# First-part weights of a mixed attention, convolution and expert layer: float32 pieces through two staging buffers, cast on chip, instead of casting DMAs

**Trace summary.** The page is one execution under the profiler, slowest core; times in us unless marked ns, Lnnn a source line. Parts: engine busy times, 40 slices in busy tenths (PEclk is TensorE's granted clock), DMA queues, the critical chain, the costliest instruction groups (busy, mean ns, idle before and its releaser), DMA issues.

```text
span 1912.6 us, 34389 instructions; the slowest of 8 cores (1776.8 to 1912.6 us)
## 1 busy us (share of the span) xinstructions
PE 1293.3 (68%) x9858; PEld 857.1 (45%) x9858; DVE 829.3 (43%) x1877; ACT 642.4 (34%) x1262; POOL 727.7 (38%) x1067
## 2 busy tenths in 40 slices
PE   3688888788788878878878771667676667663000
PEld 2366566566566656656655550333333333331000
DVE  3245545545555555545544442233333333334356
ACT  1334544444443444444434320223233333331000
POOL 4342433433343343333334214455555555551000
PEclk9799998999999999999999895888888888897555
DMA  9996865976967786696687652755857476645999
GB/s 198 187 143 129 101 102 87 104 113 86 131 81 99 111 96 110 95 125 87 89 100 86 85 101 71 270 188 183 263 180 253 133 272 217 235 144 173 307 336 371
DMA packets 86083, 298.37 MB, mean 156 GB/s; under 512 B 25709, under 2 KB 29166, under 8 KB 80000
## 3 DMA queue, kind: packets, MB, share of 16 engines
q0 software_dynamic: 47936, 167.48, 44.3%
q1 hardware_dynamic: 33360, 111.91, 26.5%
q10 hardware_dynamic: 4608, 16.78, 2.1%
HBM read 389.99 MB, written 143.16 MB: 279 GB/s over the span
## 4 chain that ended last, share of the span: by engine, by line
PE 46%; issue 12%; DVE 11%; DMA 11%; another core or an unknown queue 7%; ACT 6%; POOL 5%; SPq 1%; DVEq 1%; ACTq 0%; POOLq 0%
PE ps L415 9%; PE ps L583 7%; DMA arena<-y_scr 6%; PE ps L439 5%; PE ps L602 5%; PE ps L325 4%; PE ps L336 3%; POOL arena L1319 2%; DMA arena<-h_scr,arena 2%; PE ps L429 2%; PE ps L364 2%; DMA arena<-w_in 2%; PE ps L426 2%; PE ps L305 1%
## 5 line engine op out<-in xcount | busy, mean ns | idle before, releaser
L415 PE MATMUL ps<-arena 128*128 128x256 bf16 x2048 | 274.5, 290 | 70.8 <-DVE arena L934 64.2
L415 PEld LDWEIGHTS ps<-arena 128*128 128x128 bf16 x2048 | 208.6, 104 | 113.3 <-issue 76.9
L1341 POOL TENSOR_TENSOR arena<-arena 128x256 bf16<-128x256 f32 x128 | 92.2, 725 | 381.1 <-DVE arena L990 378.6
L583 PE MATMUL ps<-arena 128*128 128x512 bf16 x768 | 217.3, 432 | 0.9 <-issue 0.9
L602 PE MATMUL ps<-arena 128*128 128x512 bf16 x384 | 117.5, 435 | 136.9 <-ACT arena L846 103.7
L742 ACT ACTIVATE arena<-ps 128x512 bf16<-128x512 f32 x128 | 76.4, 597 | 282.7 <-PE ps L415 224.4
L1244 DVE SCALAR_TENSOR_TENSOR arena<-arena,ps 128x256 f32<-128x256 bf16 x96 | 40.5, 422 | 298.8 <-ACT arena L856 209.8
L1442 POOL DMA_INDIRECT arena<-web_scr,arena x96 | 94.8, 987 | 197.1 <-PE ps L602 148.6
L990 DVE SCALAR_TENSOR_TENSOR arena<-arena,ps 128x512 f32<-128x512 bf16 x128 | 87.8, 688 | 126.9 <-PE ps L429 124.9
L325 PE MATMUL ps<-arena 128*128 128x256 bf16 x1024 | 128.6, 280 | 16.1 <-DMA arena<-w_in 13.3
L583 PEld LDWEIGHTS ps<-arena 128*128 128x128 bf16 x768 | 84.6, 110 | 122.4 <-issue 54.3
(11 more groups left out here) (196 smaller groups left out, 2414.5 us busy)
## 6 DMA issues: line engine op xcount, KB each, us to landing
web_scr<-we_l POOLq DMA_DIRECT2D x32, 1536.0 KB, 36.5
arena<-x SPq DMA_DIRECT2D x64, 512.0 KB, 5.8
arena<-y_scr SPq DMA_DIRECT2D x32, 1024.0 KB, 15.9
out<-arena SPq DMA_DIRECT2D x32, 512.0 KB
arena<-out SPq DMA_DIRECT2D x32, 512.0 KB, 20.9
out<-arena ACTq DMA_DIRECT2D x32, 512.0 KB, 8.4
h_scr<-arena SPq DMA_DIRECT2D x32, 256.0 KB, 7.7
arena<-w_in POOLq DMA_DIRECT2D x3, 2048.0 KB, 65.4
```

The costliest lines, as they stand in the source:

```text
L415: ins = e.matmul(pg[:, half * 256:(half + 1) * 256], lhsT=Win[:, k, base + m * 128:base + (m + 1) * 128], rhs=hT[s % 2][:, k, :], start=(k ...
L583: ins = e.matmul(psb[1 + t % 2][:, :], lhsT=XT[t % 3][:, k, :], rhs=Wge[w][:, k, :], start=(k == 0), stop=(k == 7))
L1341: e.tensor_tensor(out=mergedT[:, m, :], in0=m12[m % 2][:, 0:256], in1=m12[m % 2][:, 256:512], op=ALU.add).then_inc(sem["pool_merge"], 1)
```

**Starting point.**

| | before |
|---|---|
| time, median of 3 runs | 1896.08 us (1892.28 to 1954.8) |
| time of the profiled execution | 1914.14 us |
| its span on the slowest core (core 5) | 1912.6 us |
| spans of the 8 cores | 1776.8 to 1912.6 us |
| busy: TensorE, weight loads | 1293.3 us (68%), 857.1 us (45%) |
| busy: VectorE, ScalarE, GpSimd | 829.3, 642.4, 727.7 us |
| chain that ended last, by engine | TensorE 46%, issue 12%, VectorE 11%, DMA 11% |
| DMA busy share, us 0 to 48, 48 to 96, 96 to 144, 144 to 192 | 1.01, 1.07, 1.08, 0.67 |
| TensorE granted clock in the same stretches | 1.00, 0.72, 0.96, 0.96 |
| DMA from start to landing: w_in pieces of 512, 1024, 2048 KB as bf16 | 14.7, 47.7, 65.4 us |
| the same: w_a, w_c, w_out | 86.0, 91.6, 103.0 us |

**Reference program.**

```python
h = rmsnorm(x, norm1_g)                                  # x: (8, 4096, 1024) float32
q, k, v, cb, cc, cx, g_attn, g_conv = split(h @ w_in)    # w_in: 1024 x 4352
q = rope(rmsnorm(q, q_norm_g)); k = rope(rmsnorm(k, k_norm_g))
attn = windowed_gqa(q, k, v, sink)                       # 8 heads, 2 kv heads, |i-j| <= 128
conv = cb * conv3(cc * cx)                               # 512 channels
merged = sigmoid(g_attn) * (attn @ w_attn_proj) + sigmoid(g_conv) * (conv @ w_conv_proj)
x = x + merged @ w_out                                   # 1024 x 1024
h2 = rmsnorm(x, norm2_g)
x = x + hierarchical_moe(h2)     # 32 experts, top-1 group, top-2 experts within it
```

**Modification.** The nine casting DMAs go. SyncE instead issues thirteen plain float32 loads (one of 1 MB, twelve of 2 MB) into two staging buffers: one holds later the residual tiles, the normed tiles of the second norm and their transposes, the other is the place of w_out. ScalarE casts the first half of each piece and VectorE the second, at fixed points of their lists in iterations -2 to 0, and multiplies w_in by the first norm's gain on the way; a piece can be loaded when both have cast the one before it in its buffer. The gain leaves the activations. Stage 0 of every consumer waits for the casts it needs, and the first residual load waits for all thirteen. The load of the input of stage 2 moves ahead of the main loop of SyncE. Some constants are prepared at other points.

```diff
-        xres = [A.alloc(D, F32) for _ in range(2)]
-        g1b = A.alloc(D, F32)
+        stageB = A.alloc(8192)
+        SB = Arena(stageB, 8192)
+        xres = [SB.alloc(D, F32) for _ in range(2)]
+        h2flat = SB.alloc(2 * D)
+        h2T = [SB.alloc(8 * 128).rearrange("p (k n) -> p k n", k=8) for _ in range(2)]
+        stage = [stageB.bitcast(F32), Wout.rearrange("p k n -> p (k n)").bitcast(F32)]
+        g1c = A.alloc(8, F32)
...
-        h2flat = A.alloc(2 * D)
...
+        def w_in_piece(c0, c1):
+            return w_in[:, c0:c1].rearrange("(k p) n -> p k n", p=128), Win[:, :, c0:c1], True
+
+        PIECES = [(w_in_piece(K0, CB0), 0), (w_in_piece(CC0, CX0), 1), (w_in_piece(CX0, GA0), 0), (w_in_piece(Q0, K0), 1),
+                  (w_in_piece(CB0, CC0), 0), (w_in_piece(GA0, GA0 + 512), 1), (w_in_piece(GC0, GC0 + 512), 0),
+                  ((w_a.rearrange("(c p) n -> p c n", p=128), Wa, False), 1), ((w_c.rearrange("(c p) n -> p c n", p=128), Wc, False), 0),
+                  (w_in_piece(GA0 + 512, GC0), 1), (w_in_piece(GC0 + 512, PW), 0),
+                  ((w_out[0:512, :].rearrange("(c p) n -> p c n", p=128), Wout[:, 0:4, :], False), 0),
+                  ((w_out[512:D, :].rearrange("(c p) n -> p c n", p=128), Wout[:, 4:8, :], False), 0)]
+        NP = len(PIECES)
+        P_KV, P_U, P_Q, P_CB, P_G0, P_AC, P_G1 = 1, 3, 4, 5, 7, 9, 11
+
+        def staged(n):
+
+            b = PIECES[n][1]
+            (src, dst, gain), rows = PIECES[n][0], PIECES[n][0][1].shape[1]
+            cols = dst.shape[2]
+            return b, sum(1 for m in range(n + 1) if PIECES[m][1] == b), stage[b][:, 0:rows * cols].rearrange("p (k n) -> p k n", k=rows)
...
                 if s == 0:
-                    e.wait_ge(sem["w_kv"], 16)
+                    e.wait_ge(sem["act_w"], P_KV)
+                    e.wait_ge(sem["dve_w"], P_KV)
...
-                    e.wait_ge(sem["w_g"], 32)
+                    e.wait_ge(sem["act_w"], P_G0 if m < 4 else P_G1)
+                    e.wait_ge(sem["dve_w"], P_G0 if m < 4 else P_G1)
...
-                    e.wait_ge(sem["w_rest"], 4 * 16)
+                    e.wait_ge(sem["act_w"], P_AC)
+                    e.wait_ge(sem["dve_w"], P_AC)
...
+                if s == 0:
+                    e.wait_ge(sem["act_w"], NP)
+                    e.wait_ge(sem["dve_w"], NP)
...
         @block.scalar
+            def weight_cast(n):
+
+                b, count, src = staged(n)
+                (_, dst, gain), half = PIECES[n][0], PIECES[n][0][1].shape[1] // 2
+                e.wait_ge(sem["dstg%d" % b], 16 * count)
+                if n == 0:
+                    e.wait_ge(sem["c_g1c"], 16)
+                if n == NP - 2:
+                    e.wait_ge(sem["dve_w"], NP - 3)
+                for k in range(half):
+                    ins = e.activation(out=dst[:, k, :], in_=src[:, k, :], func=AF.Copy, scale=g1c[:, k:k + 1] if gain else 1.0)
+                ins.then_inc(sem["act_w"], 1)
...
                 x_square(it + 2, 0)
+                if it == -1:
+                    weight_cast(1)
+                    weight_cast(2)
                 v_copy(n)
+                if it == 0:
+                    weight_cast(5)
+                    weight_cast(6)
...
                 x_square(it + 2, 1)
+                if it < 1:
+                    weight_cast({-2: 0, -1: 3, 0: 7}[it])
...
                 exps(i1, 5)
+                if it == 0:
+                    weight_cast(8)
                 cb_copy(it, 1)
...
                 conv_tap(it, 3)
+                if it == -1:
+                    weight_cast(4)
                 qT_copy(n, 0)
                 gate_tanh(it, 2)
+                if it == 0:
+                    weight_cast(9)
                 qT_copy(n, 1)
                 gate_tanh(it, 3)
+                if it == 0:
+                    weight_cast(10)
                 gate_tanh(it, 4)
                 gate_tanh(it, 5)
                 router_exp(p)
...
+                if it == 0:
+                    weight_cast(11)
                 gate_tanh(it, 6)
                 hT_copy(it + 2, 0)
                 gate_tanh(it, 7)
                 hT_copy(it + 2, 1)
-                if it == -2:
+                if it == 0:
+                    weight_cast(12)
...
+            def weight_cast(n):
+
+                b, count, src = staged(n)
+                (_, dst, gain), rows = PIECES[n][0], PIECES[n][0][1].shape[1]
+                e.wait_ge(sem["dstg%d" % b], 16 * count)
+                if n == NP - 2:
+                    e.wait_ge(sem["act_w"], NP - 3)
+                for k in range(rows // 2, rows):
+                    if gain:
+                        ins = e.tensor_scalar(out=dst[:, k, :], in0=src[:, k, :], scalar1=g1c[:, k:k + 1], scalar2=None, op0=ALU.mult)
+                    else:
+                        ins = e.tensor_copy(out=dst[:, k, :], in_=src[:, k, :])
+                ins.then_inc(sem["dve_w"], 1)
...
-                e.scalar_tensor_tensor(out=hb[r], in0=xt[r], scalar=rs1[r], in1=g1b, op0=ALU.mult, op1=ALU.mult).then_inc(sem["dve_h"], 1)
+                e.tensor_scalar(out=hb[r], in0=xt[r], scalar1=rs1[r], scalar2=None, op0=ALU.mult).then_inc(sem["dve_h"], 1)
...
+                if it == -1:
+                    weight_cast(1)
+                    weight_cast(2)
                 k_reduce(n)
                 k_gain(n)
+                if it == 0:
+                    weight_cast(5)
+                    weight_cast(6)
...
                 u_mult(n, 3)
+                if it == -1:
+                    weight_cast(3)
+                if it == 0:
+                    weight_cast(7)
...
                 h_norm(it + 2, 1)
+                if it == -2:
+                    weight_cast(0)
                 q_norm(n, 1)
+                if it < 1 and it >= -1:
+                    weight_cast({-1: 4, 0: 8}[it])
...
                 route_choices(p)
+                if it == 0:
+                    weight_cast(9)
+                    weight_cast(10)
                 gated(it, 2)
                 gated(it, 3)
                 gated(it, 4)
                 route_gates(p)
+                if it == 0:
+                    weight_cast(11)
...
                 gated(it, 7)
-                if it == -2:
+                if it == 0:
+                    weight_cast(12)
...
-            for c0, c1, nm in ((K0, CB0, "w_kv"), (CC0, GA0, "w_u"), (Q0, K0, "w_q"), (CB0, CC0, "w_cb"), (GA0, GC0, "w_g"), (GC0, PW, "w_g")):
-                e.dma_start(out=Win[:, :, c0:c1], in_=w_in[:, c0:c1].rearrange("(k p) n -> p k n", p=128)).then_inc(sem[nm], 16)
-            e.dma_start(out=Wa, in_=w_a.rearrange("(c p) n -> p c n", p=128)).then_inc(sem["w_rest"], 16)
-            e.dma_start(out=Wc, in_=w_c.rearrange("(c p) n -> p c n", p=128)).then_inc(sem["w_rest"], 16)
-            e.dma_start(out=Wout, in_=w_out.rearrange("(k p) n -> p k n", p=128)).then_inc(sem["w_rest"], 16)
...
+                if i == 0:
+                    e.wait_ge(sem["act_w"], NP)
+                    e.wait_ge(sem["dve_w"], NP)
                 e.dma_start(out=xres[r], in_=x[i * 128:(i + 1) * 128, :]).then_inc(sem["dxr%d" % r], 16)
...
+            def piece(n):
+                b, count, dst = staged(n)
+                if count >= 2:
+                    m = max(m for m in range(n) if PIECES[m][1] == b)
+                    e.wait_ge(sem["act_w"], m + 1)
+                    e.wait_ge(sem["dve_w"], m + 1)
+                e.dma_start(out=dst, in_=PIECES[n][0][0]).then_inc(sem["dstg%d" % b], 16)
+
             x_load(0, 0)
+            e.dma_start(out=g1c, in_=g1c_d).then_inc(sem["c_g1c"], 16)
             e.dma_start(out=cmat, in_=cmat_d).then_inc(sem["c_cmat"], 16)
-            e.dma_start(out=g1b, in_=g1b_d).then_inc(sem["c_g1b"], 16)
+            e.dma_start(out=qkg, in_=qkg_d).then_inc(sem["c_qkg"], 16)
             x_load(0, 1)
-            e.dma_start(out=qkg, in_=qkg_d).then_inc(sem["c_qkg"], 16)
-            e.dma_start(out=es, in_=sinkb_d).then_inc(sem["c_small"], 16)
+            piece(0)
             e.dma_start(out=ropeC, in_=ropeC_d.rearrange("p (i c) -> p i c", i=NT)).then_inc(sem["c_small"], 16)
             e.dma_start(out=ropeS, in_=ropeS_d.rearrange("p (i c) -> p i c", i=NT)).then_inc(sem["c_small"], 16)
+            e.dma_start(out=es, in_=sinkb_d).then_inc(sem["c_small"], 16)
             e.dma_start(out=cw, in_=cwl_d).then_inc(sem["c_small"], 16)
             e.dma_start(out=cbias, in_=cbl_d).then_inc(sem["c_small"], 16)
             e.dma_start(out=brb, in_=brb_d).then_inc(sem["c_small"], 16)
-            e.dma_start(out=g2b, in_=g2b_d).then_inc(sem["c_small"], 16)
+            piece(1)
             x_load(1, 0)
             x_load(1, 1)
+            piece(2)
+            e.dma_start(out=g2b, in_=g2b_d).then_inc(sem["c_small"], 16)
+            piece(3)
             e.dma_start(out=cmoe, in_=cmoe_d).then_inc(sem["c_cmoe"], 16)
+            piece(4)
+            x_load(2, 0)
+            piece(5)
```

(48 more changed lines are left out.)

**Forecast.** Only the first 130 of some 1900 us could change much; after them the stages run by TensorE's list as before. Terms -9 + 7 + 7 - 4 gave about +1 us: 1897 us, 8 times in 10 between 1880 and 1916.

**After the run.** Slower: a run takes 4.7% more time than it did.

The change made the kernel slower: ratio to before 1.0467, 95% interval 1.0411 to 1.0523, about 89 us of 1900. The median is 2001.5 us against 1934.5 us, each over ten runs; executions in which one half of the chip was disturbed lift both medians, and the ratio leaves them out.

The account below looks back on a forecast made before the run.

Parts of the forecast that it names:

- the strongest way to the other side: Staged loads share DMA engines with expert casts; iteration 0 stretches by 40 us, ending at 1940 us; chance 0.05.
- Earlier start: Stage 0: k, v and u pieces reach TensorE at about 30 us instead of 39, gaining 6 to 12 us.
- Cast work: Iteration 0: casts of eight pieces on ScalarE and VectorE, 20 us on engines with slack, charged at 5 to 8.
- Last loads: Last three loads run one after another behind casts, delaying residual and stage 3 input; 5 to 10 us more.
- Shorter first norm: VectorE's first norm, off the chain, may give back some us over 32 tiles; 4 us in the sum.

**Why the prediction was wrong.**

The marks below are the moments at which ScalarE starts its second copy of the transposed normed input of a stage of 256 tokens, the last thing that an iteration of the first part does for the next ones; the times are medians over the eight cores.

**The main cause.** The forecast was no change, 1897 us, within 2% at a chance of 0.92; the kernel became 4.7% slower (1.0411 to 1.0523). More than half of the loss comes from staged loads that share the DMA engines with the casts of the expert weights. With these casts moved out of the first two iterations the third stage's mark came at 231.5 us instead of 277.1, against 194.0 before: 45.6 of 83.1 us, and a 2 MB load of w_out landed in 11.33 us instead of 40.05. With a third cast added in each of these iterations the mark came 31.9 us later still. With the casts cut into small packets, same bytes, the two loads that had taken 40 us on one core took 16.31 and 13.73 us there, but the kernel gained only 22 us at this mark, as the loads behind them waited instead.

**How it works.** The expert casts are moved in packets of 33 KB that hold a DMA engine for 4.6 us; the staged loads of w_in in packets of 2 KB and 0.13 us. On each engine the queues are served in turns, so a small packet waits for a large one every time: from 80 to 95 us each queue had 67 packets, with 1.67 MB in the casts' and 0.14 MB in the loads', and on the other cores too the two counts differ by one at most. A pair of casts is 3.14 MB, 96 packets of 33 KB, six on each engine, 27 us at 4.6 us each (an estimate), and a load that runs beside it lands just after it: 40 us for two casts, 55.1 us for three. The Trainium skill says the same in "DMA: Bandwidth & Descriptors", section "Queues, rings and completion order": an engine goes round the queues packet by packet and drains a whole packet before it switches. This trace agrees, with 67 packets against 67.

**Why the kernel before doesn't have it.** There the first-part weights came on the same queue as the expert casts, which the casts joined at 65 us, behind them; w_out landed 103.0 us after its issue and nobody was waiting. The order in the queue kept the casts away from the weights: with the first pair long issued, the casting queue still had small packets from 70 to 105 us, 2 KB in the mean:

```profile
q0 software_dynamic: 2592, 5.21, 95.4%
```

The change moved the weights to another queue, where nothing does.

**The failed step.** The forecast's sum took the staged loads to run as if nothing shared the DMA engines with them; the sharing was put at nothing there. The prediction named it, but only as the strongest way to the other side, at a chance of 0.05, as 16 us for a load and 40 us once. The sum itself priced a 2 MB load at 8.3 us from the mean rate of the plain queue, 253 GB/s; the first load beside a pair of casts took 36.7 to 40.1 us on the eight cores. A mean rate says nothing of a load that alternates with 4.6 us packets, and it happened twice, in iteration 0 and at the start of iteration 1: the last piece landed at 213 us, where the forecast had all weights in place at 130. The packet size could have been read from the trace of before: once the weights were in, from 140 to 160 us, its casting queue moved 2.10 MB in 86 packets at a share of 96.4% of 16 engines. Of these 22 are under 512 bytes; the other 64 have 33 KB and at most 0.964 x 20 us x 16 / 64 = 4.8 us each. What the buffers do with a late load was priced for the last three pieces only: the piece behind it in the same buffer can't start, and SyncE, which issues everything in order, holds the input tiles back.

**Earlier start, charged at 6 to 12 us gained: missed.** TensorE began the u projections at 35.8 us instead of 39.0, 3 us earlier, since the third staged piece took 17.13 us and not 8.3, with input tiles and constants beside it. The mark of stage 1 came 3.4 us later than before. In the chain of core 7 the lead is gone with the q projections: the cast of their piece stands ahead of them (2.46 us), and their eight matmuls took 3.59 us instead of 1.74.

**Cast work, charged at 5 to 8 us: under-sized.** The durations were right, 2.54 us for four rows on ScalarE. With the expert casts late, doing the casts of the last eight pieces twice moved the marks by about 12 us, so they cost about that much once, if the first time weighs as much as the second; that was not tested by itself.

**Last loads, charged at 5 to 10 us: under-sized.** Even without expert casts the step from stage 2 to 3 took 79.3 us against 62.3. The chain there stands on the last half of w_out, 11.33 us, its cast, 2.01, and the input tile, 5.52, one after another; in the kernel before none of these is waited for. It was charged in the right place and for the right reason; only its size was off.

**Shorter first norm, 4 us back: not seen.** The 4 us had no row behind them, for the norm was off the chain by the prediction's own words. It did go from 1277 to 747 ns, but twelve stages took 788.9 us against 791.1, a difference that is small beside the spread of the cores.

**What adds up.** 45.6 us from the sharing and 37.5 us without it: 4.4 up to stage 1, 16.1 and 17.0 in the next two steps; about 12 of the 16.1 are cast work, by the doubling. Of the 17.0 about 3.4 us are TensorE's work taking longer (busy for 57.57 us at a granted clock of 0.87, against 54.13 us at 0.97 before, on core 7), the rest is waiting. How much of the 45.6 us is the lower clock after the long waits was not separated. In total time the effect of moving the casts is less clear than at the marks: with the expert casts late and the third of an iteration apart from the other two the ratio to the kernel before was 1.028 (1.016 to 1.040), and late casts, three in a row, cost the kernel before 23 us by the end of the first part.

**What to carry to other kernels.**

Before a load is moved from one DMA queue to another, ask what its old queue kept behind it, and what will run beside it in the new one: look at the size and the time of one packet of each, not at mean rates. A load behind a small staging buffer is on the critical path as soon as it is late, so bulk traffic that nobody waits for is better started when the last staged piece has landed; here that gained 45.6 us at stage 3, but the casts had to be made up for later, and the kernel was still 2.8% slower than before. And a chain of load, cast, load pays its latencies at its end even when nothing else loads the DMA engines: here 19 us for the last piece and the input tile behind it.

**What the runs showed of the hardware.**

Casts from memory to memory with whole contiguous rows of 6144 numbers went in packets of about 33 KB, 4.6 us each on a DMA engine; cut into blocks of 1024 numbers the same casts went in 3732 packets for 3.13 MB between 68 and 128 us, of which some 2200 are under 512 bytes, so about 2 KB for each of the others. A plain 2 MB load beside them took 40 us in the first case and 14 to 16 us in the second. Beside a queue of large packets a queue of small ones got one packet for one: 67 against 67 in 15 us, and 0.14 MB against 1.67. With the large packets the DMA engines moved 114 and 124 GB/s at 86% and 101% busy, counted on the bf16 side of the casts (their float32 side is twice that), while plain loads alone, from 20 to 40 us, moved 318 GB/s at 98.5%.
